# Input of a decoder layer transposed in blocks of 128 positions, with gathers that skip blocks per core

**Trace summary.** How to read it: one execution, slowest core, us unless ns; L and a number is a source line. 1 busy time by engine, 2 the same in 40 slices (tenths; PEclk the granted TensorE clock), 3 DMA queues, 4 the chain that set the end, 5 groups by cost and what they waited for, 6 DMA issues and landing times.

```text
span 204.1 us, 2897 instructions; the slowest of 8 cores (202.8 to 204.3 us)
## 1 busy us (share of the span) xinstructions
PE 186.5 (91%) x1167; PEld 117.4 (58%) x1167; DVE 71.7 (35%) x135; ACT 73.2 (36%) x142; POOL 44.2 (22%) x48
## 2 busy tenths in 40 slices
PE   4599999999999799999999989889999999998571
PEld 1199988889998786745453354323333346664241
DVE  0397985987677334405510140422000000000014
ACT  2466689546547546634641240040211120000000
POOL 2023999999091005300000000000000000000000
PEclk9999999999999999999999999969999999999997
DMA  4999999999999999999999999999999999999801
GB/s 133 276 307 306 347 362 322 305 373 328 350 324 340 326 324 346 350 337 347 353 329 340 337 352 337 332 303 350 352 334 336 348 347 340 337 334 354 297 26 51
DMA packets 11262, 64.27 MB, mean 315 GB/s; under 512 B 1385, under 2 KB 1769, under 8 KB 5106
## 3 DMA queue, kind: packets, MB, share of 16 engines
q1 hardware_dynamic: 10960, 63.94, 93.1%
q10 hardware_dynamic: 290, 0.15, 0.3%
HBM read 63.83 MB, written 0.26 MB: 314 GB/s over the span
## 4 chain that ended last, share of the span: by engine, by line
PE 71%; DMA 20%; DVE 4%; ACT 1%; issue 1%; DVEq 0%; SPq 0%; ACTq 0%
PE bank L961 28%; PE bank L1005 26%; DMA raw_loads<-in_w 17%; DMA raw_loads<-in_xw 4%; PE bank L956 3%; DVE weight_parts L730 2%; PE bank L1180 2%; PE bank L1055 2%; PE bank L1154 2%; PE bank L1164 2%; ACT weight_parts L532 1%; PE bank L1201 1%; PE bank L1222 1%; PE bank L1258 1%; PE bank L1150 1%
## 5 line engine op out<-in xcount | busy, mean ns | idle before, releaser
L730 DVE TENSOR_TENSOR weight_parts<-raw_loads,weight_parts 128x1024 fp32r<-128x1024 f32 (+2 forms) x25 | 31.2, 1269 | 9.9 <-ACT weight_parts L532 9.7
L961 PE MATMUL bank<-weight_parts,x_t 128*128 128x288 f32 (+1 forms) x168 | 31.6, 345 | 0.0
L961 PEld LDWEIGHTS bank<-weight_parts,x_t 128*128 128x128 f32 x168 | 28.2, 198 | 2.8
L532 ACT ACTIVATE weight_parts<-raw_loads 128x1024 fp32r<-128x1024 f32 (+2 forms) x25 | 23.1, 939 | 12.4 <-PE bank L961 5.2
L865 DVE BATCH_NORM_STATS2 bn_statistics<-bank 128x6 f32<-128x256 f32 x2 | 0.9, 432 | 58.6 <-PE bank L1055 58.6
L961 PE MATMUL bank<-x_t,weight_parts 128*128 128x384 f32 x96 | 18.1, 336 | 0.0
L1005 PE MATMUL bank<-raw_loads,h_t 128*64 128x512 f32 x80 | 18.1, 595 | 0.0
L961 PEld LDWEIGHTS bank<-x_t,weight_parts 128*128 128x128 f32 x96 | 17.0, 188 | 0.7
L649 ACT ACTIVATE deviation<-deviation,eps 128x1 f32<-128x1 f32 x2 | 0.6, 297 | 40.9 <-DVE deviation L873 40.9
L1005 PE MATMUL bank<-raw_loads,x_own 128*64 128x512 f32 x64 | 14.9, 597 | 0.0
L1055 PE MATMUL bank<-raw_loads,hidden_t 128*64 128x256 f32 x80 | 9.6, 383 | 3.7 <-DMA raw_loads<-in_w 3.7
(11 more groups left out here) (185 smaller groups left out, 256.7 us busy)
## 6 DMA issues: line engine op xcount, KB each, us to landing
raw_loads<-in_w SPq DMA_DIRECT2D x26, 1024.0 KB, 21.9
late_raw_loads_of_ring<-in_w SPq DMA_DIRECT2D x12, 1024.0 KB, 26.2
raw_loads<-in_w SPq DMA_DIRECT2D x12, 512.0 KB, 18.6
late_raw_loads_of_x<-in_w SPq DMA_DIRECT2D x4, 1024.0 KB, 22.5
late_raw_loads_of_values<-in_w SPq DMA_DIRECT2D x4, 1024.0 KB, 26.0
raw_loads<-in_xw SPq DMA_DIRECT2D x4, 672.0 KB, 12.6
raw_loads<-in_xw SPq DMA_DIRECT2D x4, 512.0 KB, 11.1
late_raw_loads_of_keys<-in_w SPq DMA_DIRECT2D x2, 1024.0 KB, 24.4
```

The costliest lines, as they stand in the source:

```text
L532: ins = nc.scalar.activation(high, src, copy)
L730: nc.vector.tensor_tensor(dst, src, high.bitcast(F32), ALU.subtract).then_inc(signal, 1)
L961: ins = nc.tensor.matmul(out_, stationary(s), moving(m), start=first and n == 0, stop=last and n == 2)
```

**Starting point.**

| | us |
|---|---|
| median of 3 runs | 206.34 (205.75 to 222.89) |
| the profiled execution's own time | 206.41 |
| its span, slowest core (core 7) | 204.3 |
| spans of the 8 cores | 202.8 to 204.3 |
| PE busy | 186.5 (91%) |
| DVE, ACT, POOL busy | 71.7, 73.2, 44.2 |
| read from memory | 63.83 MB, 314 GB/s over the span |

**Reference program.**

```
proj = x @ w_in
q_a, kv_a, k_r, qkv_d, gates = split(proj, (384, 640, 672, 2208))
y_a = mla_attention(q_a, kv_a, k_r, ...) @ w_o_mla        # causal, all earlier positions
y_b = dilated_attention(qkv_d) @ w_o_dil                  # causal, windows (128,1) (512,4) (2048,16)
g = sigmoid(gates + b_gate)
h = layer_norm(ALPHA * x + (g[0] * y_a + g[1] * y_b) @ w_out)
y = layer_norm(ALPHA * h + square(relu(h @ w_ff1)) @ w_ff2)
```

**Patch.** Blocks of positions, gathers and another assignment of ranges.

x is stored in 4 blocks of 128 positions with all 1024 channels (`("x", b)`, 128 partitions x 8 x 128, 512 KB each, rows of 4 KB) in place of 8 tiles of 128 channels x 512 positions. Block 0, which has the own positions, is loaded by SyncE first. Blocks 1 to 3 are gathered by GpSimd with an indirect DMA each, with a row number per partition out of a small input (`block_index`, loaded by ScalarE's queue). The numbers of the blocks behind a core's range are out of bounds, and such rows are not moved; VectorE clears the three places ahead of the gathers. A core of range r so moves r of the three blocks. The weights of the first projection follow block 0 directly on SyncE's queue. All four blocks are split ahead of the first weights, and the first multiplication waits for the last block. The own rows are split and copied once, over all channels, in place of eight times. Cores 0 to 7 had ranges 0, 0, 1, 1, 2, 2, 3, 3 and get 0, 3, 1, 2, 0, 3, 1, 2.

```diff
-UNIT_W = {"x": S, "lora": C_DQ, "uq": HEADS * QK, "ff2": FB // 2}
+UNIT_W = {"lora": C_DQ, "uq": HEADS * QK, "ff2": FB // 2}
...
-    if _n < KD:
-        SPLITS.append(("x", _n))
+    if _n == 0:
+        SPLITS += [("x", _b) for _b in range(NT)]
...
-GROUPS = [[[(kind, k), (kind, k + 1)]] for k in range(0, KD, 2) for kind in ("x", "lora")]
+GROUPS = [[[("x", b)], [("x", b + 1)]] for b in range(0, NT, 2)] + [[[("lora", k), ("lora", k + 1)]] for k in range(0, KD, 2)]
...
+def share_of(core):
+
+    q, second = divmod(core, 2)
+    parity, r = divmod(q, 2)
+    return (NT - 1 - r if second else r), parity
...
-    r, parity = divmod(core, 2)
+    r, parity = share_of(core)
...
+SKIPPED = 1 << 20
+
+
+def block_rows(core):
+
+    rows = np.arange(S, dtype=np.uint32).reshape(NT, P).T.copy()
+    rows[:, share_of(core)[0] + 1:] = SKIPPED
+    return rows
...
                 for i, (first, width, src) in enumerate(sources(group)):
+                    if group[i][0][0] == "x" and group[i][0][1]:
+                        continue
                     sp.dma_start(pair_place(SLOT[n])[:, first:first + width], src[:, 0:width]).then_inc(raw_in[SLOT[n]][i], 16)
...
+            def later_blocks():
+
+                table = a["xw" + str(FB)].rearrange("b p w -> (b p) w")
+                pool.wait_ge(index_in, 16)
+                for b in range(1, NT):
+                    u = ("x", b)
+                    pool.wait_ge(cleared, b)
+                    nc.gpsimd.indirect_dma_start(out=raw_place(u), out_offset=None, in_=table,
+                                                 in_offset=bass.IndirectOffsetOnAxis(ap=block_index[:, b:b + 1], axis=0),
+                                                 bounds_check=S - 1, oob_is_err=False).then_inc(landing(u)[0], 16)
...
+            later_blocks()
             nc.gpsimd.memset(zt[:, 0, :], 0.0).then_inc(zero_set, 1)
...
+            act.dma_start(block_index[:, :], a["index"]).then_inc(index_in, 16)
             act.dma_start(zraw[0:1, 0, 0:S + P], a["pos"]).then_inc(pos_in, 16)
...
                 ins = nc.scalar.activation(high, src, copy)
-                if u[0] == "x":
-
-                    ins = nc.scalar.activation(xs[:, u[1], 0, :], src[:, 0:OWN], copy)
+                if u == ("x", 0):
+
+                    ins = nc.scalar.activation(xs[:, :, 0, :], src[:, :, 0:OWN], copy)
...
+            for b in range(1, NT):
+                nc.vector.memset(raw_place(("x", b)), 0.0).then_inc(cleared, 1)
             for kind, n in ORDER:
...
             def lora(k, slot):
-                split(("x", k))
+                if k == 0:
+                    split(("x", NT - 1))
```

More of the change, by code:

```diff
@@ L281, in layer_kernel @@
         mask = sb("causal_mask", [P, S], F32, early)
+        block_index = sb("block_index", [P, NT], mybir.dt.uint32, early)
         cst = sb("attention_constants", [P, CONST_W], F32, early)
@@ L327, in layer_kernel @@
         raw_in = [[sem(f"raw_in{n}_{i}") for i in range(2)] for n in range(NRAW + NLATE)]
+        block_in = [sem(f"block_in{b}") for b in range(1, NT)]
         cst_in, cols_in, pos_in, ln_in = sem("cst_in"), sem("cols_in"), sem("pos_in"), sem("ln_in")
@@ L331, in layer_kernel @@
         w_high, w_low, unit_done, xo_set = (sem(n) for n in ("w_high", "w_low", "unit_done", "xo_set"))
+        index_in, cleared = sem("index_in"), sem("cleared")
         eps_set, zero_set, ident_set = sem("eps_set"), sem("zero_set"), sem("ident_set")
@@ L369, in layer_kernel @@
             for i, transfer in enumerate(group):
-                _count[SLOT[n]][i] += 16
+                if transfer[0][0] != "x" or not transfer[0][1]:
+                    _count[SLOT[n]][i] += 16
                 for u in transfer:
@@ L385, in landing @@
         def landing(u):
+            if u[0] == "x" and u[1]:
+                return block_in[u[1] - 1], 16
             return raw_in[SLOT[GN[u]]][TRANSFER[u]], RAW_COUNT[u]
@@ L392, in parts @@
             if u[0] == "x":
-                return src, xt[:, u[1], 0, :], xt[:, u[1], 1, :]
+                cs = slice(u[1] * P, (u[1] + 1) * P)
+                return src.rearrange("p (k n) -> p k n", k=KD), xt[:, :, 0, cs], xt[:, :, 1, cs]
             w = UNIT_W.get(u[0], FB)
@@ L409, in _ @@
                     if BEFORE[n][0] == "x":
-                        sp.wait_ge(xo_set, BEFORE[n][1] + 1)
+                        sp.wait_ge(xo_set, 1)
                 elif BEFORE[n] is not None:
@@ L434, in _, with own_rows @@
         def _(pool):
-            def own_rows(k):
-                u = ("x", k)
+            def later_blocks():
[7 more added lines that the diff above has]
+                                                 bounds_check=S - 1, oob_is_err=False).then_inc(landing(u)[0], 16)
+            def own_rows():
+                u = ("x", 0)
                 pool.wait_ge(*landing(u))
-                nc.gpsimd.tensor_copy(xo[:, k, :], raw_place(u)[:, 0:OWN]).then_inc(xo_set, 1)
+                nc.gpsimd.tensor_copy(xo[:, :, :], raw_place(u).rearrange("p (k n) -> p k n", k=KD)[:, :, 0:OWN]).then_inc(xo_set, 1)
+            later_blocks()
             nc.gpsimd.memset(zt[:, 0, :], 0.0).then_inc(zero_set, 1)
@@ L507, in _ @@
             for kind, n in ORDER:
-                if kind == "split" and SPLITS[n][0] == "x":
-                    own_rows(SPLITS[n][1])
+                if kind == "split" and SPLITS[n] == ("x", 0):
+                    own_rows()
                 elif kind == "dv_end":
@@ L735, in prep @@
                 dve.wait_ge(w_high, SN[u] + 1)
-                if u[0] == "x":
-                    own = xs[:, u[1], :, :]
-                    nc.vector.tensor_tensor(own[:, 1, :], src[:, 0:OWN], own[:, 0, :].bitcast(F32), ALU.subtract)
+                if u == ("x", 0):
+                    nc.vector.tensor_tensor(xs[:, :, 1, :], src[:, :, 0:OWN], xs[:, :, 0, :].bitcast(F32), ALU.subtract)
                 low(lo, src, high, w_low)
@@ L1010, in z @@
                 if n == 0:
-                    pe.wait_ge(xo_set, KD)
+                    pe.wait_ge(xo_set, 1)
                 if k == 0:
@@ L1328, in rows_of @@
         if kind == "x":
-            return x_t[rows]
+            return x_t.reshape(KD, P, NT, P)[:, :, n].transpose(1, 0, 2).reshape(P, FB)
         if kind == "lora":
@@ L1366 @@
         order = tokens_of(core)
-        own = dict(shared, **tables(True, np.ascontiguousarray(x[order].T)), const=constants(core), pos=positions(core),
+        own = dict(shared, **tables(True, np.ascontiguousarray(x[order].T)), const=constants(core), pos=positions(core), index=block_rows(core),
                    cols=np.ascontiguousarray(np.concatenate(columns + [np.tile(order[:OWN], 2)[None, :]]).T.astype(np.float32)))
@@ L1370 @@
     nc = bacc.Bacc("TRN2", target_bir_lowering=False, num_devices=NCORES, dynamic_dma_scratch_size=1024)
-    aps = {name[3:]: nc.dram_tensor(name, v.shape, F32, kind="ExternalInput").ap() for name, v in maps[0].items()}
+    aps = {name[3:]: nc.dram_tensor(name, v.shape, mybir.dt.uint32 if v.dtype == np.uint32 else F32, kind="ExternalInput").ap() for name, v in maps[0].items()}
     y = nc.dram_tensor("out_y", (P, S), F32, kind="ExternalOutput").ap()
@@ L1375 @@
     rows = [result["out_y"].reshape(2, OWN, S).transpose(1, 0, 2).reshape(OWN, D) for result in results]
-    ranges = [np.stack(rows[2 * r:2 * r + 2], axis=1).reshape(RANGE, D) for r in range(S // RANGE)]
+    of = {share_of(core): rows[core] for core in range(NCORES)}
+    ranges = [np.stack([of[r, 0], of[r, 1]], axis=1).reshape(RANGE, D) for r in range(S // RANGE)]
     return np.concatenate(ranges)[None]
```

**Effect.** Change in run time: +6.0%.

| | before | after |
|---|---|---|
| median, us | 206.44 (10 runs) | 218.92 (10 runs) |
| ratio, with its 95% interval | | 1.0595 [1.0568, 1.0622] |
| span of the slowest core | 204.3 (core 7) | 216.5 (core 1) |
| spans of the cores of range 0 (after: cores 0, 4) | 203.1, 202.8 (before: cores 0, 1) | 212.0, 213.3 |
| spans of the cores of range 3 (after: cores 1, 5) | 202.8, 204.3 (before: cores 6, 7) | 216.5, 216.1 |

The kernel became slower by 12.5 us. One execution of each kernel (222.89 and 228.74 us) was slow, and the ratio leaves it out. Core 1 has range 3 and still moves all of x. But the cores of range 0, which leave 1.57 MB out, are 9 to 10.5 us slower too: their first real products start at 20.60 and 23.56 us, where no core of the kernel before started later than 10.77.

A forecast was written before the change was run, and what follows sets the result against it. The prediction took two chains side by side, loads filling the DMA engines and TensorE almost without pause behind them. First product 7.4 us later less 4.8 us of wait gives 2.6; 206.3 + 2.6 = 208.9 us, range 204.5 to 214.

The forecast's parts named there:

- the landing of the last block: Start of the kernel: the gathered blocks of x were to land near 15 us, ahead of the splits and first product.
- The gathers begin to move data at 5 us: Start of the kernel: GpSimd's gathers of x were to begin moving data at 5 us, after the row numbers.
- They get half of the engines beside the weights, so 1.57 MB take 9.9 us: Gathers beside queued weights: 1.57 MB were to take the time of 3.1 MB, 9.9 us at 319 GB/s.
- the missing bytes are worth nothing to the slowest core: Loads: range 3 cores save no bytes; a neighbour's saving could give at most half of 4.6 us, 2.3 us.
- splits and the first product follow the last block by 3.4 us: Before the first product: splits of block 3 and first weights, 1.2 + 1.3 + 0.9 = 3.4 us, giving a start near 18.2.
- the term that TensorE can be late by 4.8 us before the end moves: Last matrix: TensorE waits 4.5 + 0.3 = 4.8 us for loads, so it may run that much later before setting the end.
- paced as before: Products after the first: TensorE paces them as before, so nothing of the 7.4 us delay is caught up until the end wait.
- The 4.6 us for 1.57 MB at 347 GB/s: Loads: the change takes up to 1.57 MB, 4.6 us at the late rate, from cores of range 0.
- the likely case: Whole kernel: first product 7.4 us later, 4.8 us absorbed, 2.6 us slower, 208.9 us; chance of within 2% 0.57.
- The strongest way to a slower time: Gathers start later or get under half the engines: TensorE 12 us later, loads pause, 214 us; slower by over 2%: 0.35.

The follow-up runs named there:

- block order without gathers: The changed kernel with blocks 1 to 3 of x loaded whole by SyncE behind block 0, ahead of the weights, no gathers or clearing: 209.39 us, ratio 1.0153.

**Why the prediction was wrong.**

The prediction gave 208.9 us, in a range of 204.5 to 214, and the kernel took 218.92: it is slower by 12.5 us where 2.6 us were forecast.

**The cause.** TensorE's first real product starts at 26.3 us in place of 10.8, because it now needs all of x and the last block of x comes by a gather that lands at 23.1 us. The kernel before, with nothing changed but products with zeros that hold its first real one back to 27.0 us, took 219.11 us, ratio 1.0611 [1.0553, 1.0668], the same as the changed kernel at 1.0595 [1.0568, 1.0622]. So a late start is enough for the whole loss. The tie is in part luck: that run got through its first products faster (it reached the same stretch of 84 products at 41.35 us, the changed kernel at 42.98) and waited longer for the last loads (2.9 against 1.1 us), so it does not settle a microsecond or two. Most of the lateness is the gathers': with the four blocks loaded whole by the ordinary queue, ahead of the weights, block 3 landed at 12.2 us, the first product started at 16.2 us on the slowest core, and the kernel took 209.39 us, 1.0153 times the kernel before.

**The step that failed** is the landing of the last block, "near 15" in the prediction and 23.1 measured. It was put together from two terms, and the first one failed:
- *The gathers begin to move data at 5 us.* Their first packet came at 12.8 us, which is 7.8 of the 8.1 us of the miss. The first gather was issued only at 7.87: the 2 KB of row numbers, issued at 0.81, landed at 6.9, and GpSimd then needed 0.9 to begin. From this issue to the first packet another 4.9 us passed, for which the prediction had nothing. With the weights held back until the gathers had landed, it was 1.9 us on the same core, so 3.0 of the 4.9 us are the company of the weights.
- *They get half of the engines beside the weights, so 1.57 MB take 9.9 us.* This held. All packets of the gathers lie between 12.8 and 22.8 us, 10.0 us, in which they moved 1.57 of 3.31 MB, 48%.

Leaving all bytes out brings the landing forward by 3.6 us only: on a core whose gathers move nothing the last one still signalled 8.2 us after its issue, against 11.8 where 1.57 MB are moved, with as many packets on its queue (432). With the weights kept off until the gathers had landed, these times were 3.1 and 5.3 us, so 5 to 6.5 us of each are the company of the weights.

The Trainium skill, "DMA: Bandwidth & Descriptors", section "Queues, rings and completion order", says that each DMA engine takes turns between the queues that have work, packet by packet. The trace agrees for the stretch in which both queues had packets, with the 48% of the bytes for the gathers. It agrees too in that the first gather landed 11 us after its issue, at 18.8, while the 512 KB weight loads of that time, the first issued at 4.6, took 19.2 us (median): the gathers did not wait behind all of the other queue. Why their first packet came 4.9 us after the issue stays open.

The same page, section "Anatomy of one DMA — SWDGE (gpsimd) path", fits a single DMA that GpSimd issues as 2.0 us plus its bytes at 436 GB/s. By that I estimate 2.0 us for a gather of nothing and 3.2 us for one of 512 KB. The quietest ones measured here, first gathers with the weights held back, took 2.3 us with nothing to move (5.75 to 8.09) and 4.3 us with 512 KB (6.33 to 10.67), a little above. Beside the weights the third gather took 8.2 and 11.8 us, behind two others, and there the measurement decides.

**What was right.** That the missing bytes are worth nothing to the slowest core, which is one that still moves all of x: putting the two cores of a range back side by side gave 1.0564 [1.0490, 1.0638], no more than with the new assignment. That gathers and weights share the engines half and half. That splits and the first product follow the last block by 3.4 us: 3.1 measured.

**A smaller miss** is the term that TensorE can be late by 4.8 us before the end moves. On the slowest core the first product is 15.5 us later and the kernel 12.5 us slower, so 3.0 us were absorbed; with the zero products 16.2 and 12.2, so 4.0; with the four blocks as plain loads 5.5 and 2.5, so 3.0. The term was 1 to 2 us too large. One reason is that the products behind the first were not paced as before, as the prediction had it: up to the stretch of 84 products the changed kernel needed 16.7 us from its first product (26.30 to 42.98), the kernel before 15.7 (10.77 to 26.48). The other is the pause of the loads, below. (The 4.6 us for 1.57 MB at 347 GB/s are 4.5; nothing hangs on it.)

**What was not foreseen in the likely case** is that the loads would pause: DMA share 0.50 from 50 to 60 us and 0.63 from 60 to 80, against 1.01 and 1.00 before. It looks like a cause of its own and is not: with the zero products in the kernel before, where the loads are those of before, the shares fall as well, to 0.77 and 0.65. The loads run ahead of TensorE by the ten places of 1 MB, and when these are full they wait for TensorE and the splits: SyncE waited 34.6 us for splits before, 50.8 with the zero products and 51.8 after the change. This is also why not all of the wait for loads at the end was there to be used: the loads came later too.

**The strongest way to a slower time**, a start 12 us later with a pause of the loads, 214 us, was the mechanism that happened, with 15.5 us. It named two ways there, and only one came: the gathers started later, but they did not get less than half of the engines. It had been given as an outer case.

**Open.** Why the first packet of a gather comes 4.9 us after its issue beside queued plain loads and 1.9 us without them, and why one without data waits so long, was not isolated. Nor was it why the first products of the changed kernel run slowly (3.08 us for the first twelve of x, against 1.74 behind zero products, at a granted clock of 1.00 from 25 to 30 us in both). The 2.5 us of block order without gathers agree with 1.57 MB more to load before the first product (about 5 us, less what is absorbed); no run takes this part away by itself.

**What to carry to other kernels.**

Ask what the first product needs and what arrives last of it: here a change that saves 1.57 MB of 64 on some cores put 2.1 MB and a chain of two dependent transfers in front of the first product, and a delay there of 5.5, 10.5 and 15.5 us cost 2.5, 6.6 and 12.5. A load that stands on the path to the start should be issued ahead of the bulk loads: plain loads of all of x, on the same queue and ahead of the weights, won back 9.5 of the 12.5 us. Skipping all rows of the gathers took 3.6 us off the last one (8.2 in place of 11.8), not the whole wait. When a transfer beside others is estimated, ask first when its data begins to move, and only then for its share. And a pause of the loads in the middle of a kernel with a fixed number of places may be the echo of an engine that started late: delay that engine in the old kernel and see if the pause comes.

**What the runs showed of the hardware that was not expected.**

- A gather whose rows are all out of bounds is not free: three of them left 432 packets on their queue, as three full ones did, and the last signalled 3.1 us after its issue with quiet engines and 8.2 us beside queued loads.
- A gather issued beside queued loads moved nothing for 4.9 us, and then took 48% of the bytes until it was done.
- A 2 KB load, issued at the same moment as the first 512 KB load of another queue, is slow and spread widely. The gathers that wait for it were first issued at 5.9 to 8.5 us on the eight cores with weights queued behind that load, and at 5.5 to 6.3 us where block 0 was alone; GpSimd's start, 0.9 us, is in both.
- Holding the bulk loads until the gathers were issued or had landed gave nearly the same ratio, 1.0323 [1.0255, 1.0391] and 1.0330 [1.0303, 1.0358]: what the gathers win, the weights lose, since in the second of these runs the first weights needed some 6 us from being let go until they could be split (14.93 to 21.01).
